# Late modulation groups moved from the feed-forward head into the A heads' part of a mixer kernel, and its last down group split by token halves

## The chip, the cores and the metric

The kernel runs on one core of a Trainium2 chip. The metric is the device time of one execution in microseconds. The names of the engines are those of the profile: PE is TensorE (PEld its weight loads), DVE is VectorE, ACT is ScalarE, POOL is GpSimd, SP is SyncE, which issues most loads.

## The reference

One transformer layer in float32 for 512 prompt tokens and 32 sample tokens (544 together), width 2048, with a modulation of six parts that comes from one condition vector per group of tokens:

```python
mod = silu(c) @ w_mod + b_mod                  # 2048 -> 6 * 2048, one row for the prompt, one for the sample
sh_a, sc_a, gt_a, sh_f, sc_f, gt_f = split(mod, 6)
h = rmsnorm(x, g_attn) * (1 + sc_a) + sh_a
z = h @ w_in                                   # q, k, v of 8 A heads and 16 B heads
o = concat(rmsnorm(diff_attention(...)), sink_band_attention(...)) @ w_out
x = x + gt_a * o
h2 = rmsnorm(x, g_ffn) * (1 + sc_f) + sh_f
u = h2 @ w_up                                  # 2048 -> 2 * 5632
gate, val = split(conv3(u), 2)                 # a causal convolution over three tokens
x = x + gt_f * ((silu(gate) * val) @ w_down)   # 5632 -> 2048
y = rmsnorm(x, g_final)
```

Outputs are y for both groups of tokens, the new keys and values, and the last two rows of u.

## The kernel before, in words

Every large matrix product is made in three passes of rounded parts (`products`, lines 1584 to 1586): high weights by high activations, high weights by low activations, low weights by high activations, each a matmul of 128 x 128 weights on 272 tokens. Tokens are worked in two halves of 272. Weights arrive from HBM in chunks of 512 KB into a ring of four buffers `w_raw`, in the order of one list, `STREAM`; SP issues them and waits until the buffer's last content was used. ACT writes the high part of a chunk (`w_hi`, line 806), DVE the low part (`w_lo`, line 1149). The order on every engine is written out in the program, and every wait is a semaphore.

The stages, in order of time:

1. Early columns of the modulation on PE and the first norm (to about 166 us).
2. The mixer: 72 halves `hf` of the in-projection, 36 slabs of 128 columns with two token halves each. The first 48 belong to the A heads, six per head. In half 6(h+1)+i the attention turn i of head h is worked between the products: scores on PE, maximum on DVE (line 1284), exp on ACT (881), `combine` on DVE (1311 to 1315), transposes and values on PE (1657, 1673), the head's norm by POOL (`rstd`, 691 and 692) and ACT (`o_norm`, 890), its transpose on PE (1682). `z_out` (line 1266) takes a finished half out of PSUM. The turns of the B heads and six tail slots follow.
3. The out-projection: 32 halves (from about 835 us), with the second norm at its end.
4. The feed-forward part: a head of four steps J without down products, a loop of ten groups of four steps with down products of the group before, and the down products of the last group, with the final norm and the stores of y.

64 of the 96 column tiles of the modulation are "late": 16 groups of four tiles, eight chunks of w_mod to a group, 128 chunks in all. A late chunk costs two instructions on DVE (`late_sum`: multiply by the prompt's condition and add, lines 1253 and 1256), two on ACT (`late_mul`: the sample's products, line 870) and two adds on POOL (`late_add`, line 708; the first chunk of a group one). When a group is complete, `late_tile` (line 1595) sums its partial sums over the partitions with one-column matmuls on PE (16 records in the trace for a group), and DVE adds the bias. Two groups can be open at once.

`LATE_AT` says in which half each chunk is worked. In a mixer half the first chunk stands, on DVE, before `combine`; a second one stands after the chunk's `w_lo` and before the maximum of the next turn. Before the change the first ten groups (80 chunks) lie in halves 2 to 49 in the pattern 2, 2, 1; four groups in the out-projection; the last two (16 chunks) in the head of the feed-forward part, where `HEAD_LATE` puts 3, 4, 5 and 4 of them into the four steps, in `STREAM` between the chunks of w_up.

At the end (`down`, `y_turn`, `squares`, `y_out`, lines 1806 to 1825 on PE, 1053 to 1092 on ACT, 1493 to 1516 on DVE) the last down group goes over the 16 column tiles in pairs. For each column tile both token halves are computed, DVE adds them to x (1358) and multiplies by g_final (1504), ACT squares (1056), POOL adds the squares (763, 766), PE transposes back to token rows, and ACT copies these into `y_nat` (1062, 1064). After the last tile: the token sums (1821), the root (1083), the reciprocal (1509), the scaling of five token tiles on ACT and DVE (1089, 1515), and five stores by SP (579, 581).

## Time and profile before

| | |
|---|---|
| median of 3 runs | 2707.74 us (2705.54 to 2710.67) |
| the profiled execution | 2706.82 us, span 2705.0 us |
| PE busy | 2619.0 us, 97% of the span |
| DVE, ACT, POOL busy | 60%, 35%, 19% of the span |
| granted PE clock, mean | 0.99 |

A busy PE is one that has a matmul in its pipeline, so a share of 97% does not tell by itself where time is lost. The rate of matmuls in a stretch, against the rate in the long loop of the feed-forward part, tells it, and so do the idle times of single matmuls with the engine that ended them. Idle time of another engine costs nothing unless PE waits for it.

### The profile page before, as it was taken

The numbers are of one execution on the slowest core, as the hardware profiler recorded it, in microseconds if no ns is written. First come the engines' busy times: TensorE is split into PE (matmuls) and PEld (weight loads), VectorE is DVE, ScalarE is ACT, GpSimd is POOL, SyncE is SP. The second block draws the span as 40 slices with busy tenths as digits, with TensorE's granted clock in tenths as the row PEclk, the third lists the DMA queues.
The fourth block names the chain that finished last, engine by engine and source line by source line (L and its number), as shares of the span: only waits on it lengthen the run. The fifth ranks groups of instructions, "written<-read, shape, count | busy, mean of one in ns | idle before, by whom it ended". The sixth has DMA issues, their size and how long they took to land.

```text
span 2705.0 us, 50278 instructions
## 1 busy us (share of the span) xinstructions
PE 2619.0 (97%) x19783; PEld 2448.8 (91%) x19783; DVE 1634.6 (60%) x3210; ACT 958.4 (35%) x1871; POOL 524.9 (19%) x461
## 2 busy tenths in 40 slices
PE   7999999999999999999999999999999999999997
PEld 2268889898988999899999999999999999999997
DVE  1469889874357888965554555555455555445554
ACT  2236666664344335422222222222222222222224
POOL 1057777761003452400000000000000000000003
PEclk9999999999999999999999999999999999999998
DMA  8886556562215654432332332233232223223231
GB/s 256 265 266 192 172 181 182 171 161 60 59 48 160 172 164 125 148 110 81 92 94 84 90 93 80 80 94 94 79 94 83 82 88 94 87 86 94 79 94 70
DMA packets 416210, 324.96 MB, mean 120 GB/s; under 512 B 44410, under 2 KB 360218, under 8 KB 414880
## 3 DMA queue, kind: packets, MB, share of 16 engines
q1 hardware_dynamic: 410032, 302.55, 37.6%
q0 software_dynamic: 5248, 14.56, 1.7%
q10 hardware_dynamic: 688, 4.47, 0.5%
q8 instruction: 169, 2.77, 0.4%
q14 instruction: 73, 0.60, 0.1%
HBM read 307.67 MB, written 14.07 MB: 119 GB/s over the span
## 4 chain that ended last, share of the span: by engine, by line
PE 84%; DVE 7%; DMA 3%; issue 2%; POOL 2%; ACT 1%; SPq 1%; ACTq 0%; DVEq 0%; POOLq 0%
PE ps L1584 25%; PE ps L1586 24%; PE ps L1585 24%; PE ps L1558 4%; DVE late_f L1256 3%; PE ps L1673 2%; PE ps L1639 2%; DMA w_raw<-in_w_out 2%; DMA w_raw<-in_w_mod 1%; PE ps L1657 1%; POOL oT L708 1%; DVE w_lo L1149 1%; SPq L547 1%; ACT w_hi L806 1%; PE ps L1595 1%
## 5 line engine op out<-in xcount | busy, mean ns | idle before, releaser
L1584 PE MATMUL ps<-x_hi,w_hi 128*128 128x272 f32 (+1 forms) x4480 | 1320.1, 295 | 32.1 <-DVE w_lo L1149 22.5
L1585 PE MATMUL ps<-x_lo,w_hi 128*128 128x272 f32 (+1 forms) x4480 | 1298.2, 290 | 0.0
L1586 PE MATMUL ps<-x_hi,w_lo 128*128 128x272 f32 (+1 forms) x4480 | 1296.2, 289 | 0.0
L1584 PEld LDWEIGHTS ps<-x_hi,w_hi 128*128 128x128 f32 x4480 | 850.3, 190 | 45.9 <-issue 27.6
L1586 PEld LDWEIGHTS ps<-x_hi,w_lo 128*128 128x128 f32 x4480 | 852.0, 190 | 0.0
L1585 PEld LDWEIGHTS ps<-x_lo,w_hi 128*128 128x128 f32 x4480 | 849.8, 190 | 0.0
L806 ACT ACTIVATE w_hi<-w_raw 128x1024 fp32r<-128x1024 f32 x368 | 375.0, 1052 | 1049.6 <-PE ps L1586 901.5
L1149 DVE TENSOR_TENSOR w_lo<-w_raw,w_hi 128x1024 fp32r<-128x1024 f32 x368 | 456.6, 1270 | 343.1 <-ACT w_hi L806 342.7
L1586 PE MATMUL ps<-y_hi,w_lo 128*128 128x272 f32 x1408 | 406.8, 289 | 0.0
L1584 PE MATMUL ps<-y_hi,w_hi 128*128 128x272 f32 x1408 | 406.1, 288 | 0.0
L1585 PE MATMUL ps<-y_lo,w_hi 128*128 128x272 f32 x1408 | 404.5, 287 | 0.0
L763 POOL TENSOR_TENSOR ext<-cv 128x544 f32<-128x544 f32 x1 | 1.5, 1509 | 1479.4 <-ACT cv L1056 1479.4
L1585 PEld LDWEIGHTS ps<-y_lo,w_hi 128*128 128x128 f32 x1408 | 265.3, 188 | 0.0
L1586 PEld LDWEIGHTS ps<-y_hi,w_lo 128*128 128x128 f32 x1408 | 264.7, 188 | 0.0
L1584 PEld LDWEIGHTS ps<-y_hi,w_hi 128*128 128x128 f32 x1408 | 264.6, 188 | 0.1
L1358 DVE SCALAR_TENSOR_TENSOR x<-ps,mod,x 128x272 f32<-128x272 f32 (+2 forms) x576 | 204.1, 399 | 69.8 <-PE ps L1586 69.8
L708 POOL TENSOR_TENSOR oT<-oT 128x512 f32<-128x512 f32 x150 | 223.7, 1492 | 33.7 <-ACT oT L870 25.7
L1415 DVE COPY u_shift<-ps 128x2 f32<-128x2 f32 x88 | 13.9, 158 | 307.4 <-PE ps L1586 307.4
L1256 DVE SCALAR_TENSOR_TENSOR oT<-w_raw,cs,oT 128x512 f32<-128x512 f32 x150 | 178.6, 1191 | 2.8
L708 POOL TENSOR_TENSOR late_f<-late_f 128x512 f32<-128x512 f32 x90 | 136.7, 1519 | 180.5 <-ACT late_f L870 175.8
L1558 PE MATMUL ps<-w_raw,cs 128*2 128x512 f32 x256 | 119.5, 614 | 13.8 <-DMA w_raw<-in_w_mod 13.1
L1256 DVE SCALAR_TENSOR_TENSOR late_f<-w_raw,cs,late_f 128x512 f32<-128x512 f32 x90 | 122.1, 1356 | 3.6 <-DMA w_raw<-in_w_mod 0.5
(195 smaller groups left out, 2095.8 us busy)
## 6 DMA issues: line engine op xcount, KB each, us to landing
w_raw<-in_w_mod SPq DMA_DIRECT2D x192, 512.0 KB, 4.6
w_raw<-in_w_up SPq DMA_DIRECT2D x176, 512.0 KB, 4.6
w_raw<-in_w_down SPq DMA_DIRECT2D x88, 512.0 KB, 4.2
w_raw<-in_w_in SPq DMA_DIRECT2D x56, 512.0 KB, 3.9
w_raw<-in_w_in SPq DMA_DIRECT2D x32, 256.0 KB, 3.7
w_raw<-in_w_out SPq DMA_DIRECT2D x16, 512.0 KB, 5.3
w_raw<-in_w_out SPq DMA_DIRECT2D x64, 128.0 KB, 3.9
x_transposed<-xT SPq DMA_DIRECT2D x4, 1088.0 KB, 8.6
```

Source lines behind the costliest of these rows:

```text
L547: sp.dma_start(dst[64 * u:64 * u + 64, 4 * m:4 * m + 4, :], src.rearrange("(i p) n -> p i n", p=64)).then_inc(ld_raw[slot], 16)
L708: ins = pool.tensor_tensor(acc, late_prod(n, 0) if p == 0 and k == 1 else acc, late_prod(n, k), ALU.add)
L806: act.activation(w_hi[c % NW][:, :], w_raw[raw][:, :], ACT.Copy).then_inc(s_hi, 1)
L1149: dve.tensor_tensor(w_lo[c % NW][:, :], w_raw[raw][:, :], w_hi[c % NW][:, :].bitcast(F32), ALU.subtract).then_inc(s_lo, 1)
L1256: ins = dve.scalar_tensor_tensor(out=acc_d(g), in0=w, scalar=c, in1=acc_d(g), op0=ALU.mult, op1=ALU.add)
L1358: ins = dve.scalar_tensor_tensor(out=x1[:, n, a:a + m], in0=b[:, a - HALF[h][0]:a - HALF[h][0] + m], scalar=mod[:, gate + n, g:g + 1], in1 ...
L1558: mm = pe.matmul(bank(7 - g % 2)[0:2, :], cs[:, kt, :], w_raw[raw][:, EG * k:EG * k + EG], start=kt == 0, stop=kt == KT - 1)
L1584: pe.matmul(out[:, 0:n], hi_w, hi_x, start=first, stop=False)
L1585: pe.matmul(out[:, 0:n], hi_w, lo_x, start=False, stop=False)
L1586: return pe.matmul(out[:, 0:n], lo_w, hi_x, start=False, stop=last)
L1639: mm = pe.matmul(S[t % 2][0:np_, pc:pc + n], zq[qi % 2][r, q0:q0 + np_], kk, start=True, stop=True)
L1673: mm = pe.matmul(B7[0:np_, oc:oc + vn], probsT[0:n, tc:tc + np_], v, start=first, stop=last)
```

## The change

Three things. (a) The two groups of the head are worked in the A heads' part of the mixer: twelve groups, two chunks in each of the halves 2 to 49; the head of the feed-forward part has no late chunk left. (b) With that the scale of the second norm is complete at the start of the out-projection, and `scales` moves there from its half 17 (`SCALE_AT`). (c) The last down group computes all 16 column tiles for the first 272 tokens, then all 16 for the other 272. The final norm, and the scaling and stores of token tiles 0 and 1 (256 tokens), run while the second half is computed. For that the eight weight chunks of the last group stay in SBUF, in `w_hi`, `w_lo` and in buffers that are free by then (`tail_w`).

```diff
-LATE1 = 10 * LPG
+LATE1 = 12 * LPG
 LATE2 = 4 * LPG
-LATE3 = 2 * LPG
+LATE3 = 0
 LSUM = 2
 LATE_AT = [2 + n * 48 // LATE1 for n in range(LATE1)] + [ZH + 1 + n * 28 // LATE2 for n in range(LATE2)]
...
-SCALE_AT = max(h for h, (g, t) in SUM_OF.items() if MOD_EARLY + LGT * g + t < SC_F + KT)
+SCALE_AT = max([ZH] + [h for h, (g, t) in SUM_OF.items() if MOD_EARLY + LGT * g + t < SC_F + KT])
...
-for _first, _then in ((0, 3), (1, 3), (1, 4), (4, 0)):
+for _first, _then in ((0, 0), (0, 0), (0, 0), (0, 0)):
...
+        FINAL = ((0, 2 * P), (2 * P, T - 2 * P))
+        FINAL_TILES = ((0, 1), (2, 3, QT))
+
+        def tail_w(c):
+
+            if c < NW:
+                return w_hi[c][:, :], w_lo[c][:, :]
+            if c < NW + 2:
+                at = slice(CW * (c - NW), CW * (c - NW) + CW)
+                return [b[1][:, :, :].rearrange("p k n -> p (k n)")[:, at] for b in (y_hi, y_lo)]
...
@@ SP @@
-            for t, ready, n in ((0, f_scd, 1), (2, f_sca, 1), (1, f_scd, 2), (3, f_sca, 2)):
+            for t, ready, n in ((0, f_scd, 1), (1, f_sca, 1), (2, f_scd, 2), (3, f_sca, 2)):
...
@@ ACT @@
+            act.wait_ge(u_done, 4 * FT)
+            for h in range(2):
+                for n in range(8):
+                    if h == 0 and n + 4 < 8:
+                        hi_last(n + 4)
+                    for kt in (2 * n, 2 * n + 1):
+                        squares(h, kt)
+                    if n:
+                        y_out(h, 2 * n - 2)
+                        y_out(h, 2 * n - 1)
+                    elif h:
+                        y_out(0, KT - 2)
+                        y_out(0, KT - 1)
+                    if h and n == 2:
+                        final_root(0)
+                    if h and n == 4:
+                        final_scale(0)
...
+            y_out(1, KT - 2)
+            y_out(1, KT - 1)
+            final_root(1)
+            final_scale(1)
...
@@ DVE @@
-            for g in range((LATE1 + LATE2) // LPG, (LATE1 + LATE2 + LATE3) // LPG):
-                dve.wait_ge(m_late, LGT * (g + 1))
-                ins = late_cols(MOD_EARLY + LGT * g, LGT, bank(4 + g % 2))
-            ins.then_inc(d_ev, 4)
+            dve.tensor_copy(tiny[:, 15:16], tiny[:, 3:4]).then_inc(d_ev, 4)
...
@@ PE @@
             for jj in range(1, GRP):
-                if jj == GRP - 1:
-                    late_tile((LATE1 + LATE2) // LPG, 0, LGT, bank(4))
                 up(jj, (4 * jj, None), 0)
                 up(jj, (4 * jj, None), 1)
-            late_tile((LATE1 + LATE2) // LPG + 1, 0, LGT, bank(5))
...
+            def down_last(h, n):
+
+                i, nn = KT * h + n, n % 2
+                if h == 0 and nn == 0:
+                    lo_ready((LAST_DOWN + n // 2, None))
+                pe.wait_ge(d_ev, DOWN0 + i + 1)
+                a, c = HALF[h]
+                hi_w, lo_w = tail_w(n // 2)
+                for kt in range(GRP):
+                    w = slice(256 * kt + P * nn, 256 * kt + P * nn + P)
+                    mm = products(last_bank(i), c, hi_w[:, w], lo_w[:, w], y_hi[0][:, kt, a:a + c],
+                                  y_lo[0][:, kt, a:a + c], kt == 0, kt == GRP - 1)
+                mm.then_inc(d_done, 1)
...
+            for h in range(2):
+                for n in range(KT):
+                    down_last(h, n)
+                    if n % 2 and n > 1:
+                        y_turn(h, n - 3)
+                        y_turn(h, n - 2)
+                    if h and n == 1:
+                        y_turn(0, KT - 2)
+                        y_turn(0, KT - 1)
+                    if h and n == 3:
+                        token_sums(0)
+                    if h and n == 7:
+                        pe.wait_ge(c_val, FT)
+                        for r in range(4):
+                            mm = pe.transpose(bank(3)[0:2 * FT, P * r:P * r + P], u_last[:, :, r], ident[:, :])
+                        mm.then_inc(uc_t, 1)
+            y_turn(1, KT - 2)
+            y_turn(1, KT - 1)
+            token_sums(1)
```

What the tables make of it is seen in the order of instructions. First DVE in the mixer, in the slot of a head that works turn 1 (it begins with the `z_out` of a q slab and ends with the maximum of the next turn). Before, with one late chunk (`L1256`, two instructions):

```order
L1266 TENSOR_SCALAR zq<-ps 128x272
L1227 TENSOR_TENSOR mod<-ps,cols 128x2 x2
L1256 SCALAR_TENSOR_TENSOR oT<-w_raw,cs,oT 128x512 x2
L1311 RECIPROCAL stats<-stats 128x1
L1312 RECIPROCAL stats<-stats 128x1
L1313 TENSOR_SCALAR stats<-stats,tiny 128x1
L1315 SCALAR_TENSOR_TENSOR scores<-scores,stats 128x256
L1149 TENSOR_TENSOR w_lo<-w_raw,w_hi 128x1024
L1284 ISA scores,stats<-ps,tab 128x384
```

The same slot in the changed kernel, whose lines are numbered 45 higher:

```order
L1311 TENSOR_SCALAR zq<-ps 128x272
L1301 SCALAR_TENSOR_TENSOR oT<-w_raw,cs,oT 128x512 x2
L1356 RECIPROCAL stats<-stats 128x1
L1357 RECIPROCAL stats<-stats 128x1
L1358 TENSOR_SCALAR stats<-stats,tiny 128x1
L1360 SCALAR_TENSOR_TENSOR scores<-scores,stats 128x256
L1194 TENSOR_TENSOR w_lo<-w_raw,w_hi 128x1024
L1301 SCALAR_TENSOR_TENSOR oT<-w_raw,cs,oT 128x512 x2
L1329 ISA scores,stats<-ps,tab 128x384
```

A second chunk stands between `w_lo` and the maximum; the slots of turn 4 get one in the same place, and no other slot of a head changes its count.

Second, DVE in the second step of the feed-forward head, between the low weight chunks of the value half's products and the end of the gate half's convolution (`ext` is an evicted half of u, `cv` its convolution). Before:

```order
L1256 SCALAR_TENSOR_TENSOR late_f<-w_raw,cs,late_f 128x512 x2
L1418 TENSOR_TENSOR ext<-ps,n_rstd 128x272
L1415 COPY u_shift<-ps 128x2
L1418 TENSOR_TENSOR ext<-ps,n_rstd 128x240
L1418 TENSOR_TENSOR ext<-ps,n_rstd 128x32
L1149 TENSOR_TENSOR w_lo<-w_raw,w_hi 128x1024 x2
L1427 COPY ext<-cols 128x2
L1430 COPY u_last<-ext 128x4
L1433 TENSOR_SCALAR cv<-ext,cols 128x546
L1436 SCALAR_TENSOR_TENSOR cv<-ext,cols,cv 128x546
L1439 SCALAR_TENSOR_TENSOR cv<-ext,cols,cv 128x546
L1256 SCALAR_TENSOR_TENSOR late_f<-w_raw,cs,late_f 128x512 x6
```

Now:

```order
L1463 TENSOR_TENSOR ext<-ps,n_rstd 128x272
L1460 COPY u_shift<-ps 128x2
L1463 TENSOR_TENSOR ext<-ps,n_rstd 128x240
L1463 TENSOR_TENSOR ext<-ps,n_rstd 128x32
L1194 TENSOR_TENSOR w_lo<-w_raw,w_hi 128x1024 x2
L1472 COPY ext<-cols 128x2
L1475 COPY u_last<-ext 128x4
L1478 TENSOR_SCALAR cv<-ext,cols 128x546
L1481 SCALAR_TENSOR_TENSOR cv<-ext,cols,cv 128x546
L1484 SCALAR_TENSOR_TENSOR cv<-ext,cols,cv 128x546
```

The eight late instructions of this step are gone, and the rest keeps its order; the other three steps lose six, ten and eight in the same way.

Third, DVE at the end. Before, a pair of column tiles takes both token halves (272, then 240 and 32), and the products by g_final are 544 wide:

```order
L1358 SCALAR_TENSOR_TENSOR x<-ps,mod,x 128x272
L1358 SCALAR_TENSOR_TENSOR x<-ps,mod,x 128x240
L1358 SCALAR_TENSOR_TENSOR x<-ps,mod,x 128x32
L1504 TENSOR_SCALAR xg<-x,cols 128x544 x2
L1149 TENSOR_TENSOR w_lo<-w_raw,w_hi 128x1024
```

In the changed kernel the first token half goes through all pairs with

```order
L1403 SCALAR_TENSOR_TENSOR x<-ps,mod,x 128x272 x2
L1570 TENSOR_SCALAR ext<-x,cols 128x256
L1570 TENSOR_SCALAR n_rstd<-x,cols 128x256
L1542 TENSOR_TENSOR y_lo<-w_raw,y_hi 128x1024
```

and the last low weight chunks go to `y_lo` and `x_lo` instead of `w_lo`; in the second token half only evictions, products by g_final and one scaling of 2048 columns are left.

## Rows read from the trace of the kernel before

**Rows 1.** Busy us (instructions) in five kinds of stretch; the first line names the columns.

```profile
core 0: us, PE busy (x) PEld busy (x) DVE busy (x) ACT busy (x) POOL busy (x), PEclk, DMA share, GB/s
172.68:210.76 38.08, 36.81 (x289) 35.74 (x287) 37.48 (x44) 19.04 (x29) 31.41 (x21) 1.00 0.76 241
172.68:585.77 413.09, 406.79 (x3087) 370.87 (x3086) 375.06 (x639) 265.79 (x616) 314.42 (x275) 1.00 0.61 186
210.76:313.11 102.35, 100.92 (x765) 91.41 (x766) 95.73 (x168) 68.37 (x162) 76.07 (x69) 1.00 0.60 184
313.11:421.61 108.50, 106.01 (x802) 95.82 (x800) 94.47 (x168) 69.58 (x166) 81.91 (x74) 1.00 0.58 176
...
1065.30:1163.40 98.10, 81.91 (x608) 81.03 (x606) 84.88 (x103) 39.38 (x60) 44.05 (x29) 0.91 0.47 138
1500.00:2000.00 500.00, 498.26 (x3948) 498.05 (x3947) 262.13 (x534) 124.91 (x180) 0.00 (x0) 1.00 0.30 89
2689.00:2703.00 14.00, 0.00 (x0) 0.00 (x0) 2.71 (x3) 3.42 (x3) 2.11 (x4) 0.51 0.89 331
```

**Rows 2.** PE in the head: start us, us, line, operation, [idle before <-releaser].

```profile
1065.10 0.29 PE L1584 MATMUL ps<-x_hi,w_hi 128*128 128x272 f32 x1
...
1082.60 0.56 PE L1584 MATMUL ps<-x_hi,w_hi 128*128 128x272 f32 x1 [5.20 <-DVE w_lo L1149]
...
1111.13 0.36 PE L1584 MATMUL ps<-x_hi,w_hi 128*128 128x272 f32 x1 [1.41 <-DVE w_lo L1149]
...
1141.93 0.56 PE L1584 MATMUL ps<-x_hi,w_hi 128*128 128x272 f32 x1 [4.46 <-DVE w_lo L1149]
...
1156.55 1.95 PE L1595 MATMUL ps<-ones,late_f 128*128 128x1 f32 x16 [0.23 <-DVE late_f L1256]
1163.44 0.59 PE L1584 MATMUL ps<-x_hi,w_hi 128*128 128x272 f32 x1 [4.95 <-DVE w_lo L1149]
```

**Rows 3.** The same windows view, after two of these waits; the granted clock is PEclk.

```profile
1084.00:1087.00 3.00, 3.00 (x15) 3.00 (x14) 2.96 (x3) 0.94 (x2) 2.35 (x2) 0.50 0.96 280
1163.00:1170.00 7.00, 6.55 (x39) 6.56 (x40) 5.29 (x14) 3.18 (x6) 0.00 (x0) 0.72 0.88 249
```

**Rows 4.** One line of the program: late instructions, ns min/median/max.

```profile
L1256 DVE SCALAR_TENSOR_TENSOR oT<-w_raw,cs,oT x150: 729/760/2414, 174.6 to 580.4; 128x512 f32<-128x512 f32 x150
...
L708 POOL TENSOR_TENSOR oT<-oT x150: 1266/1306/2856, 178.3 to 589.2; 128x512 f32<-128x512 f32 x150
```

**Rows 5.** Groups by line: busy us, mean ns of one, idle before.

```profile
L1256 DVE SCALAR_TENSOR_TENSOR oT<-w_raw,cs,oT 128x512 f32<-128x512 f32 x150 | 178.6, 1191 | 2.8
...
L870 ACT ACTIVATE oT<-w_raw,cs 128x512 f32<-128x512 f32 x160 | 105.2, 713 | 1.5 <-POOL oT L708 1.5
```

**Rows 6.** Who waited for whom, 172 to 586 us, DVE: us, times, longest.

```profile
DVE scores L1284 <- PE ps L1639: 10.9, 9, 1.9
DVE w_lo L1149 <- ACT w_hi L806: 6.9, 6, 1.9
DVE stats L1311 <- ACT scores L881: 6.3, 3, 2.1
```

**Rows 7.** The same for PE and POOL, 210 to 600 us.

```profile
PE ps L1682 <- ACT o_norm L890: 4.1, 4, 1.4
...
POOL stats L691 <- ACT square L935: 61.8, 28, 5.0
```

**Rows 8.** The same for the load queue, 240 to 585 us.

```profile
SPq L502 <- ACT oT L870: 253.5, 61, 8.2
```

**Rows 9.** Timeline of the end: DVE, ACT and the stores on SP.

```profile
2681.79 0.63 DVE L1358 SCALAR_TENSOR_TENSOR x<-ps,mod,x 128x240 f32<-128x240 f32 x2 [1.00 <-PE ps L1586]
...
2686.06 1.28 ACT L1083 ACT_TABLE_LOAD   x1
...
2688.04 3.90 ACT L1089 ACTIVATE y_nat<-y_nat,tiny 128x2048 f32<-128x2048 f32 x2 [0.28 <-DVE tiny L1510]
...
2689.36 3.56 SPq L579 DMA_DIRECT2D out_y_p<-y_nat  x4
```

More of the change, by code:

```diff
@@ L393, in build @@
         y_lo = [on(st3, "y_lo0", [P, GRP, T], F32R)]
-        fin_st = ExitStack()
-        xg = [on(fin_st, f"xg{i}", [P, T]) for i in range(2)]
-        fin_st.close()
         late_st = ExitStack()
@@ new lines, in _ @@
+            lo_last(2)
+            lo_last(3)
+            for h, (a, c) in enumerate(FINAL):
+                for n in range(8):
+                    for kt in (2 * n, 2 * n + 1):
+                        dve.wait_ge(d_done, DOWN0 + KT * h + kt + 1)
+                        gated(kt, h, last_bank(KT * h + kt), GT_F).then_inc(d_ev, 1)
+                    for kt in (2 * n, 2 * n + 1):
+                        i = KT * h + kt
+                        dve.wait_ge(d_ev, 4 + DOWN0 + i + 1)
+                        if i >= 2:
+                            dve.wait_ge(f_t, i - 1)
+                        dve.tensor_scalar(xg[kt % 2][:, a:a + c], x1[:, kt, a:a + c],
+                                          cols[:, GT, 2 * KT + kt:2 * KT + kt + 1], None, ALU.mult).then_inc(f_mul, 1)
+                    if h == 0 and n + 4 < 8:
+                        lo_last(n + 4)
+                    if h and n == 4:
+                        final_scale(0)
@@ L1519, in _ @@
+            final_scale(1)
         @block.tensor
@@ L1809, in _ @@
-            pe.wait_ge(u_ev, 4 * FT)
-            for n in range(8):
-                down(GRP * (NG - 1) + n // 2, (LAST_DOWN + 2 * (n // 2), None), (NG - 1) % 2,
-                     range(4 * (n % 2), 4 * (n % 2) + 4))
-                if n:
-                    y_turn(range(2 * n - 2, 2 * n))
-            y_turn(range(KT - 2, KT))
-            pe.wait_ge(f_ev, KT)
-            pe.wait_ge(f_add, KT - 1)
-            for t in range(QT + 1):
-                n = P if t < QT else TS
-                mm = pe.matmul(bank(0)[0:n, t:t + 1], f_sum[:, P * t:P * t + n], ones[:, 0:1], start=True, stop=True)
@@ new lines, in y_turn, with token_sums @@
+            def y_turn(h, kt):
+                i = KT * h + kt
+                pe.wait_ge(f_mul, i + 1)
+                if i >= 2:
+                    pe.wait_ge(f_ev, i - 1)
+                b = bank(2 * (kt % 2))
+                for j, t in enumerate(FINAL_TILES[h]):
+                    n = P if t < QT else TS
+                    mm = pe.transpose(b[0:n, P * j:P * j + P], xg[kt % 2][:, P * t:P * t + n], ident[:, :])
+                mm.then_inc(f_t, 1)
+            def token_sums(h):
+                pe.wait_ge(f_add, (KT - 1) * (h + 1))
+                if h:
+                    pe.wait_ge(f_sd, 1)
+                for t in FINAL_TILES[h]:
+                    n = P if t < QT else TS
+                    mm = pe.matmul(bank(1)[0:n, t:t + 1], f_sum[:, P * t:P * t + n], ones[:, 0:1], start=True,
+                                   stop=True)
+                mm.then_inc(f_sum_t, 1)
```

154 lines of the change are left out of this document (73 added, 81 removed).

## The prediction

> **What bounds the kernel now.** I read the stretches first [rows 1]. PE runs in nearly every microsecond, so what counts is its rate: in the loop it does 3948 matmuls in 500 us, 7.90 per us, at the full clock. From 1065 to 1163 us, the last three steps of the feed-forward head, it does 608 in 98.1 us, 6.20 per us, with a mean granted clock of 0.91. That is a hole, and PE's timeline shows it [rows 2]: four waits of 5.20, 1.41, 4.46 and 4.95 us, all ended by DVE's `w_lo`, and 1.95 us for the sums of a late group (those of the other, earlier, are alike). After the long waits the granted clock is 0.50, the lower of its two levels (1.2 instead of 2.4 GHz), and PE does 15 matmuls in 3 us [rows 3]. DVE is busy for 84.9 of these 98.1 us: the late chunks keep it from the low weights. In the A heads' part, 172.7 to 585.8 us, PE is full at the high clock (406.8 of 413.1 us), and DVE is nearly full too: 375.1, with 314.4 on POOL [rows 1]. What the change takes from the one place it puts into the other. The end of the program is a chain of its own, without PE [rows 9].
>
> **The sum** is made against the profiled execution, 2706.82 us with a span of 2705.0; the median of the runs shown is 0.92 us above it, which I add at the end.
>
> *The head, removed.* From the second step's first matmul at 1065.10 to the loop's first at 1163.44 [rows 2] are 98.3 us. What must be done there is 3 steps x 4 products of 16 tiles x 3 passes = 576 matmuls, at 7.896 per us 72.9 us. So 25.4 us go: the four waits are 16.0, the two sums of groups 3.9 (2 x 1.95), the rest, 5.5, is the low clock and small gaps. After 1163.44 the clock is low once more: 39 matmuls in 7 us where the loop's rate makes 55 [rows 3]; without the 0.44 us of waiting in it that is 1.6 us. Together **-27.0**. It asks that DVE, ACT and the loads keep up with 24.3 us per step without late chunks: in the loop, where a step has half as much work again, DVE is busy 52% [rows 1]. If the waits had another cause, only the 3.9 would go.
>
> *The A heads, added.* Sixteen chunks more, one in half 4 and then two per head. Each brings two instructions on DVE, two on ACT, two adds on POOL, a load of 512 KB; two groups bring their sums. Row by row:
> - PE: the two sums, **+3.9**, now on a full PE.
> - ACT: 32 instructions of 0.71 us [rows 5] are 23 us on an engine busy 266 of 413 [rows 1]; hidden, though ACT stands in order and 1.4 us per chunk would show if a softmax waited behind them.
> - Loads: 8.4 MB more in 413 us raise 186 GB/s by 20; the head had 280 GB/s for a while [rows 3]. The load queue itself waits 253.5 us for ACT to free buffers [rows 8], so it is ahead; hidden, else about 2 us per chunk in halves 2 to 5, where 241 GB/s already flow [rows 1].
> - POOL: 30 adds of 1.31 us [rows 4] are 39 us, into 98.7 idle us. They stand ahead of the head's norm (`rstd`), on which `o_norm` and PE's transposes wait. POOL waits 61.8 us in 28 times for its input there, 2.2 each, PE waited four times for `o_norm`, 4.1 us in all [rows 7]. I count nothing and make it a rival.
> - DVE: 32 instructions. Alone one takes 0.73 to 0.76 us, at most 2.41 [rows 4], 1.19 in the mean [rows 5]. DVE has 413.1 - 375.1 = 38.0 idle us [rows 1]. At the median price 24.3 us are added and fit; at the mean price 38.1 us, and DVE has no idle time left. Stretch by stretch at the mean price: halves 2 to 5 (37.5 of 38.1 us busy) have 0.6 us for one chunk of 2.4, short by 1.8; the next twelve slots (210.76 to 313.11) have 6.6 for four chunks, 9.5 us, short by 2.9; the twelve after these (to 421.61) have 14.0 and cover them. Then DVE's idle time is not all usable: it waits for scores on PE (10.9 us), for `w_hi` (6.9) and for exp on ACT (6.3) [rows 6], and of these 24 us I let 7 stay. That makes 1.8 + 2.9 + 7 = 12 us in which PE waits for DVE, **+12**. Bounds: below 0 (median price, all of it covered); above 25.5, from the strict case among the rivals. Between them I take what the mean price gives, since the added chunks stand among the same neighbours as those of that row.
>
> *The scale of the second norm*, moved by 17 halves, is a few instructions of 16 columns on DVE before it waits for PE's next half: 0, at worst 1.
>
> *The end, changed.* From DVE's last eviction at 2681.79 to the scaling at 2688.04 are 6.25 us, 1.28 of them a table load for the root; from there to the end of the span 17.0 us, with the first store issued at 2689.36 [rows 9]. Now only half the tokens remain: the table load lies earlier beside PE's products, squares and copies are half as wide and the sums three instead of five, for which I take 0.7, so -2.0. Two of the four stores of 1 MB are gone from the end: 2.10 MB at the 331 GB/s of 2689 to 2703 us [rows 1] are -6.3. PE pays ahead of its last product: the sums of the first half and four transposes, 1.2 us, and I give 1.0 for ACT, which puts a scaling of 2 us (half of the 3.90 for two [rows 9]) between its copies. **-6**. Bounds: 0 (if the last stores take as long alone) and -8.3. In the first half a weight chunk is used twice as fast, in 3.0 us; DVE has a few instructions per tile there, and the first four chunks are there as before; were it late, the price would be a wait like the 1.41 in the head [rows 2]. Products, evictions and transposes keep their number.
>
> Sum: -27.0 + 3.9 + 12 - 6 = **-17.1**: 2689.7 for the profiled execution, **2691** as a median (2690.6).
>
> **The rivals.**
> 1. *DVE covers it all* (median price): +3.9 alone in the A heads, -29.1, so **2679**. For it: PE waited for DVE hardly at all in the next twelve slots, though DVE was busy 95.7 of 102.4 us [rows 1]. Against: POOL gets 39 us more to do beside them, and the mean of 1.19 is what its present load makes of 0.76.
> 2. *DVE and POOL take turns.* The same DVE instruction takes 0.73 or up to 2.41 us, and the POOL add 1.27 or up to 2.86 [rows 4], so they do hold each other up. If added work cannot overlap at all, 32 x 0.76 + 30 x 1.31 = 63.5 us come to DVE's account against 38.0 idle: 25.5 us of waiting and not 12, -3.6, so **2704**, within what can be told from no change. Against: 375 + 314 busy us lie in 413, so 276 at least were beside each other. The Trainium skill ("SBUF — State Buffer", Who interferes with whom) says of a DVE instruction with two SBUF inputs and a reading GpSimd instruction that whichever starts first has the shared ports for the whole instruction; by that rule this rival would be the forecast, 2704. The spread of durations agrees with it, the 276 us do not show that all instructions fall under it.
> 3. *POOL's norm is late: slower.* If in each added chunk both adds (2 x 1.31 us) stand on the way to `o_norm`, PE waits 2.6 us x 16 = 42 us in place of the 12: +12.9, **2721**. It decides from 1.8 us per added chunk: 29.1 us, where nothing is left of the gain. For it are the four waits of PE that exist; against it the 2.2 us that POOL mostly waits there, which leaves 0.4 per chunk.
> 4. *The head's waits stay* because the loads of w_up or the start of the step cause them: -3.9 + 3.9 + 12 - 6, **2714**. Against: all four end with `w_lo`, and late instructions stand ahead of it on DVE.
>
> **How the numbers follow.** Forecast 0.50, with its own range 2682 to 2699 (A heads 5 to 20 instead of 12, end -8.3 to -3); rival 1 0.23, rival 2 0.14, rival 3 0.08, rival 4 0.05. A measurement of this kernel can tell about 0.2%, 5.4 us, from no change: faster is below 2702.3. Forecast and rival 1 and a third of rival 2 lie there, 0.78; rival 2's rest and some of 3 and 4 within it, 0.14; the rest is slower, 0.08. The range takes in rival 1 and rival 2 with the bounds of the end, 2676 to 2706, and leaves out rivals 3 and 4 and a bit below.
>
> **What would show it.** Right: from the second step of the head to the loop some 73 us at a granted clock of 1.00, no wait for `w_lo` above 0.5 us; the A heads' stretch 413 + 16 = 429 us with DVE busy over 97% of it and POOL above 350 us; after the last eviction 15 to 16 us to the end of the span, not 23.2. Wrong: if the A heads stay under 420 us (rival 1), if PE's waits for `o_norm` pass 20 us (rival 3), if DVE's late instructions average above 1.5 us there (rival 2), or if `w_lo` still ends waits in the head (rival 4).

## The result and the profile after

| | before | after |
|---|---|---|
| median of 6 runs each | 2707.62 us (2705.54 to 2710.67) | 2722.05 us (2717.08 to 2724.46) |
| span of the profiled execution | 2705.0 us | 2719.7 us |
| ratio, 95% interval | | 1.0049 (1.0036 to 1.0062): slower |

The prediction was 2691 us, faster; the kernel is slower by half a per cent, clear of the interval. The span can be cut at two places that both kernels have: DVE's first eviction of the out-projection (839.9 us before, 889.6 after) and its first down eviction in the loop (351.2 and 323.1 us later). That makes **+49.7** us up to the out-projection, **-28.1** from there into the loop, **-6.9** from there to the end; together +14.7, the difference of the spans. The head and the end did about what they were forecast to do. What went wrong lies in the A heads.

The windows view of the changed kernel: the A heads' part, from the eviction that opens the slot of half 2 to the one that opens that of half 50 (it answers to the second line of [rows 1]); a little after a wait in it; 100 us across the former hole in the head (it answers to the 1065.30 line there); columns as in [rows 1].

```profile
173.67:635.84 462.17, 425.83 (x3139) 384.66 (x3138) 431.69 (x678) 285.56 (x649) 369.69 (x306) 0.97 0.60 185
...
354.40:358.00 3.60, 3.57 (x11) 1.95 (x12) 2.46 (x3) 1.83 (x5) 1.02 (x3) 0.50 0.34 101
...
1080.00:1180.00 100.00, 100.00 (x790) 99.52 (x789) 65.76 (x144) 45.67 (x90) 0.00 (x0) 1.00 0.30 85
```

The head now runs at the loop's rate, 7.90 matmuls per us at clock 1.00, and the only wait of PE that the view of waits lists from 1060 to 1220 us is one of 0.3 us. The A heads' part is 462.2 us instead of 413.1. PE's account of the 49.1 us: it is busy for 19.0 us more, of which 3.9 are the two sums (their matmuls take 21.0 us in the part, 17.1 before) and about 15 are put down to the lower clock (0.97 in the mean), and idle for 30.0 us more (36.3 for 6.3). DVE's account of the same: busy 56.6 us more, idle 7.5 less.

Next the groups by line of the changed kernel in that part (DVE and ACT; they answer to [rows 5]), and min/median/max of the late instructions on DVE and POOL (as [rows 4]).

```profile
L1301 DVE SCALAR_TENSOR_TENSOR oT<-w_raw,cs,oT 128x512 f32<-128x512 f32 x180 | 240.7, 1337 | 3.4
...
L1336 DVE TENSOR_SCALAR stats<-stats 128x2 f32<-128x2 f32 x31 | 18.4, 594 | 1.1
L1298 DVE TENSOR_SCALAR oT<-w_raw,cs 128x512 f32<-128x512 f32 x12 | 12.0, 1000 | 0.0
...
L888 ACT ACTIVATE oT<-w_raw,cs 128x512 f32<-128x512 f32 x192 | 127.0, 714 | 21.4 <-POOL oT L723 20.7 <-DMA w_raw<-in_w_mod 0.5
```

```profile
L1301 DVE SCALAR_TENSOR_TENSOR oT<-w_raw,cs,oT x180: 729/1497/2968, 175.2 to 632.3; 128x512 f32<-128x512 f32 x180
...
L723 POOL TENSOR_TENSOR oT<-oT x178: 1259/1412/2816, 179.0 to 636.0; 128x512 f32<-128x512 f32 x178
```

The minimum of DVE's late instruction is what it was, 0.729 us; its median has doubled, from 0.760 to 1.497, and the mean went from 1.191 to 1.337. Slot by slot, summed from the timelines of both kernels, the 32 late instructions that were added took 35.7 us, 1.12 each, and the 160 that were there before took 217.0 us instead of 190.1. So the added work cost its own time and made the old instructions longer.

The waits in the part, PE and ACT, of the changed kernel, and the one line of the kernel before that answers to the third (us in total, times, longest):

```profile
PE ps L1733 <- ACT oT L931: 24.5, 15, 4.7
PE ps L1742 <- ACT o_norm L908: 5.7, 4, 1.8
...
ACT scores L899 <- DVE stats L1336: 91.5, 34, 5.8
ACT oT L888 <- POOL oT L723: 20.7, 10, 3.3
```

```profile
ACT scores L881 <- DVE stats L1291: 43.1, 17, 5.6
```

PE waits for `oT`, the eviction of a head's output by ACT, which ended none of the waits of PE that this view lists for the kernel before. ACT stands in order: `oT` comes behind the exponentials, and these wait for the maximum on DVE. One such place on the timeline of the changed kernel (start, us, engine, line; the bracket is idle time and what ended it):

```profile
343.57 2.34 DVE L1194 TENSOR_TENSOR w_lo<-w_raw,w_hi 128x1024 fp32r<-128x1024 f32 x1
...
344.91 2.15 POOL L723 TENSOR_TENSOR oT<-oT 128x512 f32<-128x512 f32 x1
...
345.84 3.90 DVE L1301 SCALAR_TENSOR_TENSOR oT<-w_raw,cs,oT 128x512 f32<-128x512 f32 x2
...
347.88 2.98 POOL L723 TENSOR_TENSOR oT<-oT 128x512 f32<-128x512 f32 x2
349.66 0.68 DVE L1329 CUSTOM_DVE_ANT_0 scores<-ps,tab 128x512 f32<-128x512 f32 x1
...
351.19 0.72 ACT L899 ACTIVATE scores<-scores,stats 128x512 f32<-128x512 f32 x1 [5.75 <-DVE stats L1336]
...
351.55 1.53 DVE L1301 SCALAR_TENSOR_TENSOR oT<-w_raw,cs,oT 128x512 f32<-128x512 f32 x2
...
353.94 0.35 ACT L931 ACTIVATE oT<-ps,gsub 128x128 f32<-128x128 f32 x1
...
354.43 0.98 PE L1733 MATMUL ps<-v_nat,probsT 128*128 128x128 f32 x3 [4.66 <-ACT oT L931]
```

From the top: beside POOL's adds, `w_lo` takes 2.34 us and two late instructions 3.90; with POOL idle the next two take 1.53. The maximum (L1329) starts only then, ACT has waited 5.75 us for it, and PE 4.66 us for ACT. After it the granted clock is 0.50 (the lower level, 1.2 GHz; the 354.40 line above).

The end, timeline of the changed kernel (it answers to [rows 9]):

```profile
2689.81 1.28 ACT L1096 ACT_TABLE_LOAD   x1
...
2698.72 14.09 SPq L594 DMA_DIRECT2D out_y_p<-y_nat  x4
...
2706.63 0.63 DVE L1403 SCALAR_TENSOR_TENSOR x<-ps,mod,x 128x240 f32<-128x240 f32 x2 [0.88 <-PE ps L1646]
...
2711.77 1.04 SPq L594 DMA_DIRECT2D out_y_p<-y_nat  x2
```

The four issues of line 594 begin at 2698.72; the last line shows the last two of them again. The table load and the first stores lie ahead of the last eviction, and from that eviction to the end of the span are 13.1 us instead of 23.2. The rest of the way from the loop's first down eviction took 3 us longer in this execution, so that 6.9 us are left.

### The profile page after: what moved, and what is told of

It reads as the page before. It is cut to its first block, busy times and chain, and to the rows that moved or that the text cites. A ratio compares the mean times of both kernels' runs of the same rounds, so it can differ in the third digit from the quotient of the medians.

```text
span 2719.7 us, 50410 instructions
## 1 busy us (share of the span) xinstructions
PE 2629.0 (97%) x19783; PEld 2453.4 (90%) x19783; DVE 1645.7 (61%) x3232; ACT 962.4 (35%) x1904; POOL 540.5 (20%) x476
## 4 chain that ended last, share of the span: by engine, by line
PE 77%; DVE 13%; issue 5%; DMA 3%; ACT 1%; SPq 1%; DVEq 0%; ACTq 0%
PE ps L1644 23%; PE ps L1646 22%; PE ps L1645 22%; DVE oT L1301 6%; PE ps L1618 4%; DVE w_lo L1194 2%; DMA w_raw<-in_w_out 2%; PE ps L1733 2%; DVE late_f L1301 1%; PE ps L1699 1%; DVE scores L1329 1%; DMA w_raw<-in_w_mod 1%; SPq L562 1%; ACT w_hi L824 1%; PE ps L1717 1%
## 5 line engine op out<-in xcount | busy, mean ns | idle before, releaser
L1644 PEld LDWEIGHTS ps<-x_hi,w_hi 128*128 128x128 f32 x4480 | 851.0, 190 | 30.7 <-issue 16.8
L1646 PE MATMUL ps<-y_hi,w_lo 128*128 128x272 f32 x1344 | 388.3, 289 | 0.0
L1644 PE MATMUL ps<-y_hi,w_hi 128*128 128x272 f32 x1344 | 387.7, 288 | 0.0
L1645 PE MATMUL ps<-y_lo,w_hi 128*128 128x272 f32 x1344 | 386.1, 287 | 0.0
L723 POOL TENSOR_TENSOR oT<-oT 128x512 f32<-128x512 f32 x180 | 272.2, 1512 | 18.7 <-ACT oT L888 8.2
L1645 PEld LDWEIGHTS ps<-y_lo,w_hi 128*128 128x128 f32 x1344 | 253.2, 188 | 0.0
L1644 PEld LDWEIGHTS ps<-y_hi,w_hi 128*128 128x128 f32 x1344 | 252.6, 188 | 0.0
L1403 DVE SCALAR_TENSOR_TENSOR x<-ps,mod,x 128x240 f32<-128x240 f32 (+2 forms) x576 | 203.8, 400 | 65.1 <-PE ps L1646 65.1
L1301 DVE SCALAR_TENSOR_TENSOR oT<-w_raw,cs,oT 128x512 f32<-128x512 f32 x180 | 240.7, 1337 | 3.4
L888 ACT ACTIVATE oT<-w_raw,cs 128x512 f32<-128x512 f32 x192 | 127.0, 714 | 21.4 <-POOL oT L723 20.7
L899 ACT ACTIVATE scores<-scores,stats 128x257 f32<-128x257 f32 (+7 forms) x160 | 84.3, 529 | 129.2 <-DVE stats L1336 129.2
```

What stands on the lines that cost most here:

```text
L723: ins = pool.tensor_tensor(acc, late_prod(n, 0) if p == 0 and k == 1 else acc, late_prod(n, k), ALU.add)
L888: ins = act.activation(late_prod(n, k), w_raw[RAW_OF[x] % NR][:, LG * k:LG * k + LG], ACT.Copy, scale=cs[:, kt, 1:2])
L899: ins = act.activation(sb, sb, ACT.Exp, bias=st[0:np_, 4 + i:5 + i], accum_out=st[0:np_, 8 + i:9 + i])
L1301: ins = dve.scalar_tensor_tensor(out=acc_d(g), in0=w, scalar=c, in1=acc_d(g), op0=ALU.mult, op1=ALU.add)
L1403: ins = dve.scalar_tensor_tensor(out=x1[:, n, a:a + m], in0=b[:, a - HALF[h][0]:a - HALF[h][0] + m], scalar=mod[:, gate + n, g:g + 1], in1 ...
L1644: pe.matmul(out[:, 0:n], hi_w, hi_x, start=first, stop=False)
```

## The experiments

Three theories are tried. Theory 1: DVE is the engine that the A heads' part is made of, and each late chunk costs it more than its own time, because POOL's adds make DVE's instructions longer. Theory 2: it is the order; the second chunk stands ahead of the maximum, and ACT and PE wait for that. Theory 3: POOL, with twelve groups, holds back ACT (in `late_mul`) and the head's norm. In the table "part" is the A heads' part as above, "DVE" the busy time of DVE there, "late" the mean of DVE's accumulating late instruction, "out" the start of the out-projection's evictions; all four of the profiled execution.

| run | part, us | DVE, us | late, us | out, us | median, us | ratio to before (95%) |
|---|---|---|---|---|---|---|
| before | 413.1 | 375.1 | 1.19 | 839.9 | 2707.6 | |
| the change | 462.2 | 431.7 | 1.34 | 889.6 | 2722.1 | 1.0049 (1.0036 to 1.0062) |
| 1 tail alone | 414.3 | 374.4 | 1.20 | 838.9 | 2697.6 | 0.9969 (0.9957 to 0.9981) |
| 2 groups alone | 462.7 | 432.3 | 1.34 | 886.5 | 2725.1 | 1.0060 (1.0044 to 1.0075) |
| 3 maximum first | 447.1 | 436.9 | 1.27 | 873.7 | 2705.4 | 0.9995 (0.9986 to 1.0005) |
| 4 DVE ten | 445.4 | 420.9 | 1.39 | 870.5 | 2701.7 | 0.9980 (0.9971 to 0.9989) |
| 5 POOL small | 409.0 | 305.4 | 0.76 | 837.5 | 2668.7 | 0.9857 (0.9842 to 0.9872) |
| 6 both last | 533.7 | 456.8 | 1.46 | 955.3 | 2781.6 | 1.0272 (1.0256 to 1.0287) |
| 7 B heads | 412.8 | 374.9 | 1.19 | 851.3 | 2684.2 | 0.9918 (0.9905 to 0.9932) |
| 8 POOL ten | 426.3 | 411.6 | 1.20 | 852.8 | 2685.4 | 0.9911 (0.9894 to 0.9928) |
| 9 half shared | 504.4 | 379.4 | 0.84 | 927.3 | 2762.1 | 1.0199 (1.0183 to 1.0214) |
| 10 B heads, end of slot | 412.5 | 372.4 | 1.18 | 854.1 | 2686.8 | 0.9921 (0.9907 to 0.9935) |
| 11 half by group | 462.8 | 437.6 | 1.02 | 887.1 | 2722.3 | 1.0053 (1.0036 to 1.0070) |
| 12 B heads, thin | 412.6 | 374.5 | 1.19 | 849.0 | 2681.1 | 0.9899 (0.9882 to 0.9915) |

In run 4 "late" is the mean of the full-width instructions; in runs 9 and 11 it is that of the 180 that the change has too. Each ratio is against runs of the kernel before on the same chip.

### 1 and 2: the two parts of the change, each alone

Run 1, against the change:

```diff
-LATE1 = 12 * LPG
+LATE1 = 10 * LPG
-LATE3 = 0
+LATE3 = 2 * LPG
...
-for _first, _then in ((0, 0), (0, 0), (0, 0), (0, 0)):
+for _first, _then in ((0, 3), (1, 3), (1, 4), (4, 0)):
```

with the two `late_tile` of the head and their `late_cols` back, and `scales` back in half 17 of the out-projection. Run 2 makes the opposite edits in the kernel before and keeps its old end.

> Only the last down group by token halves; the two late groups stay in the head. The trace of the whole change has 1507.0 us from the loop's first down eviction to the end of its span, the kernel before has 1513.9. If that is the tail's own work, this run is 6 to 7 us faster than the kernel before (near 2701 us, ratio 0.9975), with about 13 us from the last eviction to the end in place of 23.2. If the tail only gains because the head handed it another state, the run stays within 2 us of the kernel before.

> Only the two late groups go from the head to the A heads; the old tail. If the parts of the change are independent, the sum of their stretches holds: A heads' part +49 us (413 to 462), head -28 us, so +21 us against the kernel before (near 2729 us, ratio 1.0078). If the loss needed the new tail in any way, it is well under that.

The new end alone is worth 8.4 us (2697.6 against 2706.0 on that chip), a little over what was expected. The moved groups alone cost 19.1 us; the expected ratio of 1.0078 is just over the interval, while the stretches of its own profile are as forecast: +46.6 us to the out-projection, -24.6 from there to the loop. Added up, the two are +10.7 us where the change has +14.4, each of the three known to some 3 us; so the parts are independent as far as these runs tell, and the loss belongs to the groups.

### 3: the maximum ahead of the second chunk

```diff
-                for n in end:
-                    late_sum(n)
                 if next_ahead(k) is not None:
                     softmax_max(next_ahead(k))
+                for n in end:
+                    late_sum(n)
```

> The whole change, but the second late chunk of a half stands behind the next turn's maximum on VectorE, not ahead of it. Theory 1, VectorE's time is what the A heads' part is made of: the order moves nothing, the part stays at 454 to 470 us (462 in the change) and the run within 8 us of the change. Theory 2, the late chunk delays the maximum, ScalarE's exponentials wait for it (91.6 us of waits on the maxima in that part) and TensorE for ScalarE: the part falls to 440 us or less, TensorE's 25.5 us of waits ahead of the value products go, and the run is 20 us or more faster than the change.

Neither: 15.1 of the 49.1 us come back (447.1), and 15.0 us of the run, each kernel taken against the one before on its own chip. DVE is even busier than in the change, with 10.2 idle us instead of 30.5. The windows view and the waits of this run:

```profile
172.53:619.63 447.10, 420.08 (x3134) 381.24 (x3132) 436.92 (x679) 286.16 (x648) 378.29 (x305) 0.99 0.64 191
```

```profile
PE ps L1733 <- ACT oT L931: 15.7, 12, 1.7
...
ACT scores L899 <- DVE stats L1336: 69.9, 25, 3.8
```

PE's waits for `oT` are 15.7 instead of 24.5 us, the longest 1.7 instead of 4.7, and the clock is 0.99 in the mean instead of 0.97. So theory 2 holds for a third of the loss; what is left is a DVE with hardly any idle time.

### 4, 5 and 8: less work on one engine

Run 4 takes about two groups' worth of sums from DVE alone, run 8 the same share from POOL alone, run 5 nearly all of POOL's adds, each by working on 8 columns instead of 512 with the same instructions and waits. The other columns of these sums are left out, so these three kernels do not compute the whole modulation. The core of run 4 (the add is narrowed in the same way):

```diff
+                    m = 8 if n < LATE1 and n % 6 == 5 and n % LPG else LG
-                    w, c = w_raw[RAW_OF[x] % NR][:, LG * k:LG * k + LG], cs[:, kt, 0:1]
+                    w, c = w_raw[RAW_OF[x] % NR][:, LG * k:LG * k + m], cs[:, kt, 0:1]
...
```

The edit of runs 5 and 8, in `late_add` (run 8 has `n < LATE1 and n % 6 == 5 and p` as the condition):

```diff
+                m = 8 if n < LATE1 and p else LG
                 for k in range(1 if p == 0 else 0, LK):
-                    ins = pool.tensor_tensor(acc, late_prod(n, 0) if p == 0 and k == 1 else acc, late_prod(n, k),
-                                             ALU.add)
+                    ins = pool.tensor_tensor(acc[:, 0:m], late_prod(n, 0)[:, 0:m] if p == 0 and k == 1 else acc[:, 0:m],
+                                             late_prod(n, k)[:, 0:m], ALU.add)
```

> The whole change, but of every sixth late chunk of the A heads VectorE sums 8 columns in place of 512, so that it carries about ten groups' work while ScalarE and GpSimd carry twelve; the early half of those sums is left out of the result. Theory 1 (VectorE's time): about 28 operations of 1.34 us go, so the part falls by about 30 to 38 us, to 424 to 432 us, and the run is near 2686 to 2692. Theory 3 (GpSimd's twelve groups hold ScalarE and the norm back): the part stays above 450 us and the run above 2710.

> The whole change, but GpSimd's additions for the late groups of the A heads work on 8 columns in place of 512 (same number of instructions, same waits); that half of the sums is left out of the result. Theory 1a, VectorE's late work is long because the two engines take turns (in the fourth run an 8-column operation of VectorE took 0.21 us at the least and 0.52 in the mean): VectorE's late operation falls from 1.34 us to 1.1 or less, the two-column negation from 594 ns to about 150, VectorE's busy time by 55 to 70 us, and the part from 462 to 415 to 425 us, where TensorE is the bound; the run is near 2676 to 2684. Theory 1b, VectorE's operations are long by themselves: their means stay, the part stays above 450 us.

> The counterpart of the fourth run: of every sixth late chunk of the A heads GpSimd adds 8 columns in place of 512, VectorE does all; the late half of those sums is left out of the result. If the two engines take turns, an operation is worth its own time whichever engine does it: the fourth run took 32 operations of VectorE from 0.73 us to 0.21, 16.6 us, and its part was 16.8 us shorter (445.4 for 462.2). Here 32 additions go from 1.26 to 0.19 us, 34 us, and the part should be near 428 us, the run 30 to 36 us under the change, 2686 to 2692. If VectorE's own work is what counts and its length comes from elsewhere, the part stays above 450 us.

Run 5, the windows view and DVE's largest groups in the part:

```profile
173.01:582.05 409.04, 409.04 (x3119) 374.37 (x3118) 305.38 (x678) 285.43 (x648) 150.93 (x308) 1.00 0.64 208
```

```profile
L1302 DVE SCALAR_TENSOR_TENSOR oT<-w_raw,cs,oT 128x512 f32<-128x512 f32 x180 | 136.9, 760 | 4.8 <-DMA w_raw<-in_w_mod 1.4
L1195 DVE TENSOR_TENSOR w_lo<-w_raw,w_hi 128x1024 fp32r<-128x1024 f32 x48 | 58.9, 1227 | 47.3 <-ACT w_hi L825 47.3
```

This run decides between 1a and 1b. DVE carries the same 192 late instructions as in the change, with nothing moved in its order, and is busy for 126.3 us less; the late one takes 0.760 us in the mean, near its least (0.73). So it is POOL's adds that make DVE's instructions long. PE is busy in all of the part, at clock 1.00, and with twelve groups in it the part is 4.1 us shorter than with ten before; the adds of the old ten are small here too. The gain is larger than forecast (DVE was to fall by 55 to 70 us). The two-column negation fell to 350 ns only, not to 150.

Run 4 missed: 16.8 us of the part came back, not 30 to 38. I had priced the 32 instructions at the mean of 1.34 us that contention makes of them; alone they are 0.73 us, and at 8 columns 0.21 at the least (0.52 in the mean), so that 32 x (0.73 - 0.21) = 16.6 us of own work were taken away. That speaks against theory 3 alone: with POOL's twelve groups untouched the part fell, though not by what theory 1 said. By itself it does not fix a price: DVE's busy time fell by 10.8 us only, as its full-width instructions rose to 1.39 us. Run 8, priced by own times, came out near its forecast: 426.3 us for about 428, and 2685.4 us for 2686 to 2692. There PE hardly waits for `oT`, and the clock is 1.00; run 8, the windows view and then PE's waits:

```profile
174.67:600.94 426.27, 416.85 (x3139) 378.82 (x3138) 411.57 (x678) 286.66 (x649) 335.55 (x306) 1.00 0.65 201
```

```profile
PE ps L1734 <- ACT oT L932: 3.5, 9, 0.7
```

Runs 5 and 8 give POOL's add a price on DVE: 126.3 us for 168 adds made small is 0.75 us each, and (431.7 - 411.6) / 32 = 0.63 in run 8. The part of run 8 fell by more than DVE's 20.1 us, by 35.9: DVE's idle time fell as well, from 30.5 to 14.7 us, and the granted clock rose from 0.97 to 1.00.

### 6: both chunks last

```diff
-                for n in begin:
-                    late_sum(n)
...
-                for n in end:
-                    late_sum(n)
                 if next_ahead(k) is not None:
                     softmax_max(next_ahead(k))
+                for n in list(begin) + list(end):
+                    late_sum(n)
```

> The whole change, but both late chunks of a half stand behind the next turn's maximum on VectorE. The third run moved one of them and took 15 of the 49 us back. If the order is most of the loss, this one takes 25 us or more back in all (part at 437 us or less, run at 2697 or less). If what is left is the turns of VectorE and GpSimd, the part stays at 440 to 455 us and the run at 2700 to 2712.

Neither: it is 75.5 us slower than the kernel before. A new wait came in, seen in the waits of ACT and of SP from 170 to 720 us (13.8 and 6.4 us in the change):

```profile
ACT w_hi L824 <- DMA w_raw<-in_w_in: 174.6, 46, 6.7
...
SPq L544 <- DVE oT L1301: 220.6, 50, 7.1
```

A late chunk lies ahead of a weight chunk in the list of loads. It keeps its buffer of the ring until DVE has used it, and SP, which issues loads in order, holds the weights back behind that. Here a late chunk could be worked later only if it were also loaded later; that was not tried.

### 9 and 11: work for DVE instead of POOL

If POOL's add costs 1.26 us of turns and DVE could make the same sum in 0.73, giving DVE more work should help. In run 9 DVE makes the second sum of every other chunk straight from the loaded chunk (`on_dve` is `n < LATE1 and n % 2`, and its first instruction waits for `late_p` at `n + 1`, the add of the chunk before); in run 11 that of the first four chunks of each group, and ACT and POOL work only on the last four. The core of run 11:

```diff
+        def on_dve(n):
+            return n < LATE1 and n % LPG < LPG // 2
...
+                for k in range(LK if on_dve(n) else 0):
+                    kt = LK * (n % LPG) + k
+                    w, c = w_raw[RAW_OF[x] % NR][:, LG * k:LG * k + LG], cs[:, kt, 1:2]
+                    if kt == 0:
+                        ins = dve.tensor_scalar(acc_p(g), w, c, None, ALU.mult)
+                    else:
+                        dve.wait_ge(late_q, LK * LPG // 2 * g + kt)
+                        ins = dve.scalar_tensor_tensor(out=acc_p(g), in0=w, scalar=c, in1=acc_p(g),
+                                                       op0=ALU.mult, op1=ALU.add)
+                    ins.then_inc(late_q, 1)
```

> The whole change, all of it computed, but in the A heads the second sum of every other chunk is made by VectorE straight from the loaded chunk, so that VectorE gets 96 operations more (0.73 us each alone, 70 us) and ScalarE and GpSimd lose 96 each (GpSimd 1.26 us each, 121 us). VectorE is the busiest vector engine already (431.7 of 462.2 us). If the two take turns, 121 us of turns go and 70 come: 51 us less, the part at 411 to 430 us with TensorE as the bound at 411, and the run at 2672 to 2692. If VectorE's work is the bound by itself, the part is 500 us or more and the run above 2750.

> As the ninth run (the whole change, half of the second sums moved from ScalarE and GpSimd to VectorE, all of it computed), but split so that the engines do not wait for each other inside a half: VectorE makes the second sum of the first four chunks of a group, GpSimd adds the last four. In the ninth run VectorE's operations had become short (0.78 and 0.84 us) and VectorE waited 107 us for GpSimd's addition of the same half. If the turns are the price, those waits go and the part is 411 to 435 us, the run at 2672 to 2696 us. If adding 70 us of work to the busiest engine is the price, the part is above 455 us and the run above 2715.

Run 9 was slower by a wait of its own (DVE, 175 to 670 us): in a half, DVE's sum has to follow POOL's add on the same accumulator.

```profile
DVE oT L1322 <- POOL oT L734: 107.0, 38, 4.1
```

Run 11 has no such wait, and it gained nothing:

```profile
171.71:634.55 462.84, 429.21 (x3137) 388.11 (x3136) 437.57 (x774) 227.66 (x553) 241.99 (x223) 0.97 0.61 186
```

DVE has 96 instructions more, 70 us of own time, and is busy for only 5.9 us more: the other 64 are lengthening that went with 84 adds of POOL. That is 0.76 us per add, near run 5, and it is what DVE pays for making the sum itself. By the turns alone the part should have been 84 x 1.26 - 70 = 36 us shorter; that rule, priced by POOL's whole time, falls here. What holds in runs 5, 8 and 11 is the smaller price: an add of POOL costs DVE 0.63 to 0.76 us, half to three fifths of its 1.26. The run also speaks against theory 3 in its plain form: POOL is busy for 242.0 us, less than the 314.4 of the kernel before, and ACT for 227.7, and with DVE as busy as in the change the part is as long. ACT still waits 19.4 us for POOL's adds in it.

### 7, 10 and 12: another place for the two groups

In the kernel before DVE is busy for 100.0 of 222.2 us in the rest of the mixer, POOL for 27.9. What keeps late groups out of there is space: their buffers lie in the columns of `oT` that the B heads fill. The last four of these columns are filled last, and hold one group at a time.

```diff
-LATE1 = 12 * LPG
+LATE1 = 10 * LPG
+LATEB = 2 * LPG
+LATE_B = [52, 53, 54, 54, 55, 55, 56, 56, 60, 60, 61, 61, 62, 62, 63, 63]
...
+        late_b = oT[:, KT - 4:KT, :].rearrange("p k n -> p (k n)")
...
+            return late_at(n, (2 * LG if in_b(n) else 2048 + CW * (n % 2)) + LG * k, LG)
...
-                        act.wait_ge(m_late, LATE1 // LPG * LGT)
+                        act.wait_ge(m_late, (LATE1 + (LATEB if TURNS[pp][0] >= KT - 4 else 0)) // LPG * LGT)
```

Run 10 puts each chunk from half 54 on at the end of its slot, on all engines, and two of them into half 64 instead of 63:

```diff
+    if 54 <= hf < ZH:
+        return [], c[part:part + 1] if parts == 2 else c
```

Run 12 is run 7 with this list:

```diff
+LATE_B = [50, 51, 52, 53, 53, 54, 55, 56, 60, 60, 61, 62, 62, 63, 64, 64]
```

> The two groups go neither to the head nor to the A heads but to the B heads' part, where VectorE is busy 42.6 of 91 us, ScalarE 38.0 and GpSimd 5.4 (634 to 725 us in the kernel before), one group at a time in a half-size buffer; A heads as before, new tail. If a late chunk costs only where the vector engines are full: A heads 413 us, B heads longer by the sums and small waits alone (3 to 8 us), head -28, tail -7, so 2674 to 2680 us, ratio 0.988 to 0.991. If a late chunk costs wherever attention runs, because it stands ahead of the work that TensorE waits for: 16 chunks of about 2.4 us, up to +35 us in the B heads' part and 2700 to 2706 us.

> As the seventh run (two groups in the B heads' part, new tail), but there each late chunk is the last thing of its slot on all three engines, behind the copies and sums that TensorE waits for. The seventh run's B heads' part was 235.6 us against 222.2, of which 3.6 in the first slot with a late chunk and 5.5 in halves 60 to 63. If the place in the slot makes that, this part is 4 to 8 us shorter than in the seventh run and the run at 2676 to 2681 us; if it is the turns with GpSimd or the sums on TensorE, it stays within 3 us of the seventh.

> As the seventh run, with the 16 chunks of the two groups spread thinner: from half 50 on, two in a half only in 53, 60, 62 and 64. In the seventh run halves 52 and 53, with one chunk each, took as long as before (10.02 and 6.38 us) and the halves with two took 0.1 to 3.6 us more. If a second chunk in a half is what costs, the B heads' part is 3 to 6 us shorter than 235.6 and the run at 2678 to 2682 us; if each chunk costs, it stays within 2 us of the seventh run.

Run 7 lies between its two cases: the A heads as before, the B heads' part (from the end of the A heads' part to the eviction of half 71) 235.6 us instead of 222.2, so +13.4 where 3 to 8 was expected, and 2684.2 us. The place within the slot is not it: run 10 has 235.0. Thinner spacing is, by the part: run 12 has 230.2, and 2681.1 us in all, both inside what was expected, though the intervals of the ratios of runs 7 and 12 overlap. Slot by slot, against the kernel before, the seven halves of run 7 with two chunks took 9.9 us more and the two with one 0.0; in run 12 the four halves with two took 3.3 us more and the eight with one 1.1. (Halves 60 to 63 of run 7 took 4.1 us more, not the 5.5 of run 10's expectation.) Windows view of that part, the kernel before and then run 12:

```profile
585.77:807.96 222.19, 217.91 (x1715) 197.07 (x1713) 99.99 (x367) 94.32 (x311) 27.93 (x42) 1.00 0.25 62
```

```profile
586.92:817.09 230.17, 223.48 (x1747) 202.03 (x1745) 135.75 (x408) 114.08 (x343) 73.84 (x72) 0.99 0.36 95
```

The same two groups that cost 49 us among the A heads cost 8 here, 3.6 of them in the slots without a chunk, where the sums stand (3.9 by the forecast's price). Run 12 is 27 us faster than the kernel before and beats both kernels.

## Why the prediction was wrong

- **The head, -27.0: right.** 28.1 us went from the out-projection's start to the loop, 27.1 of them behind the first eviction of the head. No wait of PE for `w_lo` is left there (two of 0.9 and 0.3 us lie in the out-projection), and the clock is 1.00.
- **The end, -6: right in kind, a little small.** 6.9 us in the change, 8.4 (median) alone. The stretch behind the last eviction fell by 10.1, more than forecast (13.1 for 15 to 16). What was paid ahead of it, 2.2 in the forecast, is 3 us in the trace of the change and 0.6 in that of run 1, so a single execution does not fix it.
- **PE's sums, +3.9: right**; measured 21.0 - 17.1 = 3.9.
- **The scale of the second norm, 0: right** as far as it shows: from the out-projection's first eviction to the head's first are 217.5 us before and 216.5 after.
- **ACT and the loads at nothing: nearly.** ACT waited 20.7 us for POOL's adds in `late_mul` (1.5 before), where I had counted nothing queued behind them. How much the 20.7 add was not tried by itself; it stayed at 20.5 in run 3, where 15 us of the part came back, and at 19.4 in run 11, where none did. The new waits of PE end at ACT, 24.5 us of them at `oT`, and where the timeline was followed ACT itself was waiting for DVE's maximum. That path was not in the sum: no row of the prediction shows the 43.1 us that ACT waited for the maximum before the change, and they became 91.5.
- **DVE, +12 (bounds 0 and 25.5): the step that failed.** PE's waits and the clock took 45 us. Two assumptions were in it. First, DVE's account grows by 32 instructions at the old mean of 1.19 us, "since the added chunks stand among the same neighbours": 38.1 us. The added instructions themselves came near that, 35.7 us. But DVE's busy time grew by 56.6, because POOL got 30 adds more and an add lengthens DVE's late work beside it: the 160 old late instructions took 26.9 us more, which the sum had at nothing. With the price of runs 5, 8 and 11 the sum would have been 32 x 0.73 + 30 x 0.7 = 44 us; the other 12 are not accounted for. Second, that DVE's 38.0 idle us would take up all but 12: only 7.5 of them did. An idle DVE was waiting for PE's products and scores, for `w_hi` or for exponentials, and these come late when DVE itself is late. Run 3 fits this loop: with the same work in another order DVE's idle time fell by 20 us and the part by 15, through shorter waits of ACT and PE and a clock that falls less (0.99).
- **The upper bound failed too.** It added own times of both engines and still let all idle time count as cover. The top of the range is also too low by its own terms: rival 2 with the end at its bound of 0 is 2710 us, not 2706. The measured time lies outside of either.
- **Rival 2 (they take turns, 2704)** named the right mechanism; run 5 shows it. Its price was wrong in two ways: 63.5 us on DVE's account were 56.6, and the idle time was no cover. The Trainium skill ("SBUF — State Buffer", SBUF: two separate sides) says that of a DVE instruction with two SBUF inputs and a reading GpSimd instruction the first to start keeps the shared ports to its end. The timeline agrees where two such instructions meet (3.90 us beside adds, 1.53 without). Over the whole part an add is not paid in full: half to three fifths of its time fall on DVE.
- **Rival 3 (POOL's norm is late, 2721)** gave the right time for a wrong reason, which is luck: PE's waits for `o_norm` are 5.7 us, not 42. **Rival 1** (A heads under 420) and **rival 4** (waits in the head) are out.
- Of the signs that I named, "DVE busy over 97%" did not come either (431.7 of 462.2 is 93%; by the forecast's own numbers it would have been 413 of 429, 96%), and the sign for rival 2, a mean over 1.5 us, would have missed it at 1.34.

## What to carry to other kernels

Work that is "hidden" on VectorE beside GpSimd has to be priced by what it does to the other instructions, not by its own mean: here each 1.26 us add of GpSimd took 0.63 to 0.76 us from VectorE. Where engines hand work around in a ring, idle time of one of them is poor cover for new work: here 7.5 of 38.0 idle us were used. Idle time in which an engine waits for one that in turn waits for it should not be counted. Before work is moved from a full place, look for the emptiest one and ask what keeps it empty: here it was a buffer, and half of it was enough.

## What the runs showed of the hardware that was not expected

An instruction of VectorE on 8 columns, 0.21 us at the least, took 0.52 us in the mean beside GpSimd's adds (run 4), and a two-column negation, 0.14 us at the least, took 594 ns in the mean and up to 1.97 us in the change (748 ns in the kernel before, 350 in run 5). Measured by their own time these two lose more than the late instruction (0.73 and 1.34); a one-column multiplication kept its 0.27 us. After PE's wait of 4.66 us the granted clock was 0.50 until 362 us, 8 us beyond the wait's end (windows of 1 us); in run 3, where no wait of PE is longer than 2.2 us, the part's mean is 0.99.
